# Spreading softmax factors by broadcast transfers, and pooling in chunks of 512 tokens through the attention of dilation 1

## The edit

The factors of a head are computed on 32 partitions, from statistics that are stored by token order, and stored as f32; a transfer with a partition broadcast then writes 256 tokens of all three factors to all 128 partitions (tiles fb, two buffers), and the DVE multiplies from there (FIN, eight per head). Results of dilations 4 and 16 are written as bf16 over the f32 sums that they came from (ys is a view of nums). The pooling is done in 16 chunks of 512 tokens, one every two or three pairs. The halo keys of the four heads of dilation 1 are projected in one step (KH). The first slab of the output projection orders its products so that those of late parts come last, and the slots and waits of its weight loads are changed.

```diff
     for j in range(3):
         fill.update(spread(head_groups(1, j + 1), [8 * j + n for n in (0, 0, 1, 1, 2, 3, 4, 5, 6)]))
-    fill.update(spread(head_groups(0, 0), (24, 25, 26, 27, 28, 31, 32, 33, 34)))
+    fill.update(spread([("KH",)] + head_groups(0, 0), (23, 24, 25, 26, 27, 31, 32, 33, 34)))
     for j in range(4):
         extra[8 * j + 10] = [("ST", 1, j)]
     order += attention_order(1, fill, extra)
-    order += [("V", 0, b) for b in range(17)]
+    order += [("V", 0, 0), ("UH",)] + [("V", 0, b) for b in range(1, 17)]
 
...
-        fill.update(spread(head_groups(0, j + 1), [8 * j + n for n in (0, 0, 1, 1, 2, 3, 4, 5, 6)]))
-    for j in range(4):
-        extra.setdefault(8 * j + 10, []).append(("ST", 0, j))
+        fill.update(spread(head_groups(0, j + 1), [8 * j + n for n in (0, 0, 1, 2, 3, 4, 5, 6)]))
+    for j in range(3):
+        extra.setdefault(8 * j + 9, []).append(("ST", 0, j))
         extra.setdefault(8 * j + 12, []).append(("FAC", j))
-        for q in range(4):
-            extra.setdefault(8 * j + 14 + q, []).append(("FB", j, q))
-    pool = {
-        24: [("UH",), ("U", 3, 0)], 25: [("U", 3, 1)], 26: [("U", 3, 2)], 27: [("U", 3, 3)],
-        28: [("U", 2, 0), ("POST", 3, 0)], 29: [("POST", 3, 1), ("MIX", 3, 0)],
-        30: [("U", 2, 1), ("POST", 3, 2), ("MIX", 3, 1)], 31: [("POST", 3, 3), ("MIX", 3, 2)],
-        32: [("U", 2, 2), ("MIX", 3, 3)], 33: [("U", 2, 3)],
-        34: [("U", 1, 0), ("POST", 2, 0)], 35: [("U", 1, 1), ("POST", 2, 1), ("MIX", 2, 0)],
-        36: [("U", 1, 2), ("POST", 2, 2), ("MIX", 2, 1)], 37: [("U", 1, 3), ("POST", 2, 3), ("MIX", 2, 2)],
-        38: [("U", 0, 0), ("MIX", 2, 3), ("POST", 1, 0)], 39: [("U", 0, 1), ("POST", 1, 1), ("MIX", 1, 0)],
-        40: [("U", 0, 2), ("POST", 1, 2), ("MIX", 1, 1)], 41: [("U", 0, 3), ("POST", 1, 3), ("MIX", 1, 2)],
-        42: [("MIX", 1, 3), ("POST", 0, 0), ("POST", 0, 1), ("MIX", 0, 0), ("POST", 0, 2), ("MIX", 0, 1),
-             ("POST", 0, 3), ("MIX", 0, 2), ("MIX", 0, 3)],
-    }
-    for k in range(24, 36):
-        fill.setdefault(k, []).extend(pool[k])
+        for e in range(8):
+            extra.setdefault(8 * j + 15 + 3 * e // 4, []).append(("FIN", j, e))
+    extra.setdefault(33, []).append(("ST", 0, 3))
+    extra.setdefault(36, []).append(("FAC", 3))
+    for e in range(8):
+        extra.setdefault(38 + e // 4, []).append(("FIN", 3, e))
+
+    for n, k in enumerate((2, 5, 7, 10, 13, 15, 18, 21, 23, 26, 29, 32, 33, 34, 35, 36)):
+        c, q = 3 - n // 4, n % 4
+        fill.setdefault(k, []).append(("U", c, q))
+        extra.setdefault(k + 1, []).append(("POST", c, q))
+        extra.setdefault(k + 2, []).insert(0, ("MIX", c, q))
     order += attention_order(0, fill, extra)
-    for k in range(36, 43):
+    for k in range(36, 42):
         order += extra.get(k, [])
-        order += pool[k]
+        order += fill.get(k, [])
     return order
...
     gbc_d = din("gbc_in", [4, 128, D])
     out_d = nc.dram_tensor("out", [NT, D], F32, kind="ExternalOutput").ap()
     num_d = nc.dram_tensor("num_d", [2, 4, 128, NT], F32, kind="Internal").ap()
-    stat_d = nc.dram_tensor("stat_d", [3, 4, 2, 16, 128], F32, kind="Internal").ap()
-    f_d = nc.dram_tensor("f_d", [4, 9, NT], BF16, kind="Internal").ap()
+    stat_d = nc.dram_tensor("stat_d", [4, 2, 3, NT], F32, kind="Internal").ap()
+    f_d = nc.dram_tensor("f_d", [4, 3, NT], F32, kind="Internal").ap()
...
             nums = [sb(sx, f"nums{i}", [128, 2, 512], F32) for i in range(2)]
-            yb = sb(sx, "yb", [128, 3, 512], BF16)
-            cal = sb(sx, "cal", [128, 2, 3, 128], F32)
-            frow = [sb(sx, f"frow{i}", [32, 512], BF16) for i in range(2)]
+            fb = [sb(sx, f"fb{i}", [128, 3, 256], F32) for i in range(2)]
+            y0 = [sb(sx, f"y0_{i}", [128, 512], BF16) for i in range(2)]
+
+        ys = [n[:, :, :].bitcast(BF16)[:, :, 0:512] for n in nums]
         wr[1] = sb(st, "wr1", [128, 8192], BF16)
         with ExitStack() as sx:
             k2 = [sb(sx, f"k2_{j}", [128, 16, 2, 128], BF16) for j in range(2)]
...
-                elif s[0] == "FB":
-                    _, j, q = s
-                    if (j, q) == (0, 0):
-                        pe.wait_ge(const_pool.sem, const_pool.when("s"))
-                    pe.wait_ge(frow_in[q % 2].sem, frow_in[q % 2].when((j, q)))
-                    for g in range(3):
-                        bk = group(s + (g,))
-                        pe.matmul(bk[:, :], sel[:, g, :], frow[q % 2][:, :], start=True, stop=True
-                                  ).then_inc(fill.sem, fill.tick(s + (g,)))
+                elif s[0] == "KH":
+                    wv = slab(s)
+                    bk = group(s)
+                    for j in range(4):
+                        for kc in range(KC):
+                            t = pe.matmul(bk[:, j * 128:(j + 1) * 128], wv[:, kc, j * 128:(j + 1) * 128],
+                                          xnH[:, kc, 384:512], start=(kc == 0), stop=(kc == KC - 1))
+                    t.then_inc(fill.sem, fill.tick(s))
...
+
+            def out_first(b, wv):
+
+                key = ("out", 0, 0, b)
+                bk = group(key)
+                for kk in OUT_K:
+                    if (b, kk) == (0, OUT_K[0]):
+                        pe.wait_ge(mix0_in.sem, mix0_in.when())
+                    elif kk == 7 and b % 2 == 0:
+                        pe.wait_ge(fin_dve.sem, fin_dve.when((3, b // 2)))
+                    elif (b, kk) == (0, 0):
+                        pe.wait_ge(copy_act.sem, copy_act.when(("MIX", 0, 3)))
+                    t = pe.matmul(bk[:, :], hnT[:, kk, b * 128:(b + 1) * 128], wv[:, kk, :],
+                                  start=(kk == OUT_K[0]), stop=(kk == OUT_K[-1]))
                 t.then_inc(fill3.sem, fill3.tick(key))
 
...
                         pe.wait_ge(mix_in[b].sem, mix_in[b].when(tt))
-                    elif (a, b) == (0, 0):
-                        pe.wait_ge(mix0_in.sem, mix0_in.when())
-                        pe.wait_ge(copy_act.sem, copy_act.when(("MIX", 0, 3)))
-                    if a == 0 and tt == 0 and b % 4 == 0:
-                        pe.wait_ge(fin_dve.sem, fin_dve.when((3, b // 4, 2)))
                     wv = slab3(("out", tt, a))[:, :].rearrange("p (a b) -> p a b", a=KC)
-                    by_token(("out", tt, a, b), hnT[:, :, b * 128:(b + 1) * 128], b, wv, KC)
+                    if tt == 0 and a == 0:
+                        out_first(b, wv)
+                    else:
+                        by_token(("out", tt, a, b), hnT[:, :, b * 128:(b + 1) * 128], b, wv, KC)
                     if a == 3 and b >= 2:
...
-                    _, c, m = s
-                    u = (u0, u1)[pool_no[c] % 2]
-                    if pool_no[c] >= 2:
-                        sc.wait_ge(post_dve.sem, post_dve.when((c + 2, 3)))
+                    n = pool_no[s[1:]]
+                    if n >= 2:
+                        sc.wait_ge(post_dve.sem, post_dve.when(pool_at[n - 2]))
+                    elif n == 0:
+                        sc.wait_ge(fill.sem, fill.when(("UH",)))
                     sc.wait_ge(fill.sem, fill.when(s))
-                    sc.copy(u[:, 16 + 512 * m:528 + 512 * m], bank[place[s]][:, :]).then_inc(copy_act.sem, copy_act.tick(s))
+                    sc.copy(u[n % 2][:, 16:528], bank[place[s]][:, :]).then_inc(copy_act.sem, copy_act.tick(s))
...
-                elif s[0] == "FB":
-                    _, j, q = s
+                    t.then_inc(fac_dve.sem, step("end"))
+                elif s[0] == "FIN":
+
+
+                    _, j, e = s
+                    q, c0 = e // 2, e % 2 * 256
+                    ve.wait_ge(fb_in[e % 2].sem, fb_in[e % 2].when((j, e)))
+                    ve.wait_ge(num_act.sem, num_act.when((0, j, 3)))
                     ve.wait_ge(nums_in[q % 2].sem, nums_in[q % 2].when((j, q)))
-                    ve.wait_ge(num_act.sem, num_act.when((0, j, 3)))
                     direct = j == 3 and q < 2
-                    if direct:
-                        ve.wait_ge(fin_dve.sem, fin_dve.when((2, 3, 2)))
-                    elif (j, q) != (0, 0):
-                        prev = (j, q - 1) if q else (j - 1, 3)
-                        if prev in ((3, 1),):
-                            prev = (2, 3)
-                        ve.wait_ge(y_out.sem, y_out.when(prev))
-                    for g in range(3):
-                        src = num0[j % 2][:, q * 512:(q + 1) * 512] if g == 0 else nums[q % 2][:, 2 - g, :]
-                        dst = hnT[:, 4 + 4 * g + j, q * 512:(q + 1) * 512] if direct else yb[:, g, :]
-                        ve.wait_ge(fill.sem, fill.when(s + (g,)))
-                        ve.tensor_tensor(out=dst, in0=src, in1=bank[place[s + (g,)]][:, :], op=ALU.mult
-                                         ).then_inc(fin_dve.sem, fin_dve.tick((j, q, g)))
+                    if direct and e == 0:
```

(179 more changed lines are left out.)

123 lines of the change are left out of this document (36 added, 87 removed).

## The computation

```python
xn = rms_norm(h, norm_mix_g[i])
proj = xn @ w_in[i]                       # (B,S,5120): u_pool | q | k | v
# pooling: windows 2, 4, 8, 16, each on 128 channels
outs.append((c[:, 1:] - prev) / cnt - uf[..., sl])       # trailing mean minus token
mixed = jnp.einsum('bsgc,gcd->bsgd', pooled, pool_w)     # then * pool_scale
# attention: 12 heads of 128; (window, dilation) (128,1), (512,4), (2048,16), 4 heads each
logits = jnp.where(mask, scores + bias, NEG_INF)
m = jnp.max(logits, axis=-1, keepdims=True)
den = jnp.sum(jnp.exp(logits - m), axis=-1, keepdims=True)
out = (jnp.exp(logits - m) @ v) / den;  lse = m + jnp.log(den)
# each group's output is weighted by its share of the denominators over the groups
alpha = softmax(stack(lses, axis=2), axis=2)
y_attn = (stack(outs, axis=2) * alpha[..., None])
h = h + concatenate([y_pool, y_attn]) @ w_out[i]
h = h + (silu(hn @ w_gate[i]) * (hn @ w_up[i])) @ w_down[i]
h = h + sigmoid(rms_norm(h, g) @ w_ple_gate[i]) * (p[i] @ w_ple_proj[i])
y = rms_norm(h, final_norm_g)
```

## The kernel as it stood

| what | us |
|---|---|
| median of 3 runs | 3412.65 (3403.52 to 3756.23) |
| the profiled execution's own time | 3405.81 |
| its span, slowest core | 3404.8 |
| spans of the 8 cores | 3372.9 to 3404.8 |
| PE busy | 3184.3 (94%) |
| DVE busy | 942.4 (28%) |
| ACT busy | 609.0 (18%) |
| first product of the output projection in the chain of work that ended last | 1002.0 |

### One profiled run, no edit

One profiled execution on the slowest core, in us unless ns is written; L12 is line 12 of the kernel. 1 busy time (PEld: TensorE's weight loads), 2 busy tenths in 40 slices (PEclk: granted clock), 3 DMA queues, 4 the chain that ended last, 5 costly groups with the idle time before them and its releaser, 6 DMA issues.

```text
span 3404.8 us, 41442 instructions; the slowest of 8 cores (3372.9 to 3404.8 us)
## 1 busy us (share of the span) xinstructions
PE 3184.3 (94%) x16060; PEld 1513.8 (44%) x16060; DVE 942.4 (28%) x1293; ACT 609.0 (18%) x1101; POOL 262.7 (8%) x295
## 2 busy tenths in 40 slices
PE   5999999996679999999999998989999999999988
PEld 2545555443224444444444443444444444444443
DVE  3452514244552221121121133522210210210335
ACT  3441413222211200000000022312000000000123
POOL 3310000000000000000000010300000000000002
PEclk9999999997789999999999998999999999999989
DMA  8443822304559437455456354993375554553542
GB/s 211 135 121 52 123 37 45 68 5 72 96 143 176 68 50 107 74 86 75 62 87 88 52 87 78 213 194 63 50 106 80 79 77 68 87 83 58 87 78 99
DMA packets 248810, 308.25 MB, mean 91 GB/s; under 512 B 24960, under 2 KB 227888, under 8 KB 240560
## 3 DMA queue, kind: packets, MB, share of 16 engines
q0 software_dynamic: 193616, 204.67, 40.1%
q1 hardware_dynamic: 55008, 100.94, 10.6%
HBM read 469.27 MB, written 32.59 MB: 147 GB/s over the span
## 4 chain that ended last, share of the span: by engine, by line
PE 89%; DMA 6%; DVE 2%; issue 1%; SPq 1%; ACT 1%; POOL 0%; another core or an unknown queue 0%; DVEq 0%; ACTq 0%; POOLq 0%
PE bank L780 36%; PE bank L728 30%; PE bank L623 11%; PE bank L641 7%; DMA mix_d<-yb 1%; DMA wr<-w_in 1%; DMA frow<-f_d 1%; PE bank L707 1%; DMA hnT<-mix_d 1%; PE bank L742 1%; PE bank L606 1%; DMA pb<-pc 1%; SPq L1482 1%; PE bank L673 1%; PE bank L661 1%
## 5 line engine op out<-in xcount | busy, mean ns | idle before, releaser
L780 PE MATMUL bank<-hnT,wr 128*128 128x512 bf16 x5632 | 1217.5, 379 | 3.9 <-ACT hnT L928 3.9
L780 PEld LDWEIGHTS bank<-hnT,wr 128*128 128x128 bf16 x5632 | 550.8, 98 | 667.2 <-issue 4.1
L728 PE MATMUL bank<-wr,act 128*128 128x512 bf16 x2816 | 610.7, 379 | 0.0
L728 PE MATMUL bank<-wr,hnT 128*128 128x512 bf16 x2048 | 459.1, 384 | 17.3 <-DMA hnT<-mix_d 10.0
L938 ACT ACTIVATE sg<-bank 128x512 f32<-128x512 f32 x240 | 143.3, 597 | 1709.5 <-PE bank L780 1535.4
L1188 DVE TENSOR_TENSOR act<-sg,bank 128x512 bf16<-128x512 f32 x176 | 121.0, 687 | 1094.7 <-PE bank L780 1094.7
L728 PEld LDWEIGHTS bank<-wr,act 128*128 128x128 bf16 x2816 | 275.1, 98 | 329.9
L623 PE MATMUL bank<-xnT,wr 128*128 128x512 bf16 x1792 | 408.9, 382 | 9.7 <-DVE xnT L987 6.7
L1155 DVE TENSOR_TENSOR h<-bank,h 128x512 f32<-128x512 f32 x320 | 220.7, 692 | 586.3 <-PE bank L728 531.0
L728 PEld LDWEIGHTS bank<-wr,hnT 128*128 128x128 bf16 x2048 | 202.0, 99 | 263.3 <-issue 31.0
L623 PEld LDWEIGHTS bank<-xnT,wr 128*128 128x128 bf16 x1792 | 175.1, 99 | 203.8 <-issue 17.3
(11 more groups left out here) (107 smaller groups left out, 1442.3 us busy)
## 6 DMA issues: line engine op xcount, KB each, us to landing
wr<-w_gate POOLq DMA_DIRECT2D x22, 2048.0 KB, 17.8
wr<-w_up POOLq DMA_DIRECT2D x22, 2048.0 KB, 26.2
wr<-w_down POOLq DMA_DIRECT2D x24, 1536.0 KB, 16.3
x<-xh SPq DMA_DIRECT2D x32, 1024.0 KB, 6.1
wr<-w_in POOLq DMA_DIRECT2D x10, 2048.0 KB, 22.0
wr<-w_out POOLq DMA_DIRECT2D x8, 2048.0 KB, 31.6
wr<-w_pg POOLq DMA_DIRECT2D x8, 2048.0 KB, 26.7
out<-h SPq DMA_DIRECT2D x16, 1024.0 KB, 4.8
```

Source lines behind the costliest of these rows:

```text
L728: t = pe.matmul(bk[:, :], src[:, kk, :], wv[:, kk, :], start=(kk == 0), stop=(kk == nk - 1))
L780: t = pe.matmul(bk[:, :], wv[:, kc, (fl % 4) * 128:(fl % 4 + 1) * 128], hnT[:, kc, s * 512:(s + 1) * 512], start=(kc == 0), stop=(kc == KC ...
```

## A guess before measuring

PE was taken to bound most of the kernel, but waits behind DMA and DVE the attention of dilation 1. 110 us gained minus 45 us given back made 65 us: 3405 - 65 = 3340 us, range 3295 to 3385 us.

## Measured

The kernel now needs 2.7% more time.

The changed kernel took 3499.8 us (median of 4 executions, 3487.25 to 3529.2), the kernel before 3412.65 us in the same comparison (median of three executions, 3403.52 to 3425.05). The ratio of the two is put at 1.027 with a 95% interval of 1.0228 to 1.0311: slower by 2.7%. The profiled execution took 3499.6 us, its span is 3498.4 us on the slowest core (core 5). In some executions the cores of one die ran at a lower granted clock and took some per cent longer; these are left out everywhere, and of a profile taken in one only the cores of the other die are used.

What follows compares the result with a forecast made beforehand.

Steps and rivals of the forecast that it cites:

- 110 us given free: Whole kernel: nearly all of 82 us of PE waits, plus an estimated 30 us from factor products and clock.
- 45 us given back: Estimated part of the gain lost to added transfers and the DVE behind them, with two buffers and two pairs of slack.
- 82.0 us of PE waits: Attention of dilation 1: PE waits for factor rows (47.2 us), pooled sums (10.5, 10.3) and banks (7.1, 6.9), nearly all freed.
- A head's transfers need about 45 us: Per head: about 6.8 MB at about 150 GB/s, more time than the PE needs for its part of a head.
- The DVE stands in order behind them, and its bias additions with it: In the heads: DVE work, bias additions included, queues behind the transfers; part of the estimated 45 us given back.
- two buffers and two pairs: Slack set against DVE waits for a head's transfers, with an estimated 45 us of the gain still given back.
- The other side: Broadcast loads at half rate beside weight transfers, every head waiting about 30 us more on the DVE: about 3430 us; no separate chance.
- the gain of 65 us: Whole kernel: net forecast gain, 110 us minus 45 us, taking 3405 us to 3340 us.
- The clock: Granted clock was 0.68 in a stretch with PE waits; clock and removed factor products together were to give 30 us.

## Looking back

### Why the prediction was wrong

**The main cause.** The kernel became slower because the factors are now spread by transfers that read each row of DRAM 128 times, and because the DVE takes the multiplications that wait for them in order. With 30 of the 32 factor loads left out the kernel took as long as before (ratio 0.9981, 0.9962 to 0.9999), against 1.027 with them; from the first to the fourth store of factors its slowest core then needed 173.5 us instead of 254.5 us. With as many bytes read from 384 different rows of x those three heads needed 201.1 us, and one execution took 3437.8 us against 3499.8 us. So the repeated row makes up half to two thirds of the loss (53 of the 81 us on these cores, 36 of 74 us by the medians of the cores); the rest goes with the loads and their bytes. That x was not written just before, as the factors were, is the one difference that is not taken apart.

**The sum.** Predicted were 110 us given free and 45 us given back. With 30 of the 32 loads left out the time was 3407.6 us (median), 0.2% less than before, so hardly any of the 110 us is there; and the loads cost about 92 us (3499.8 - 3407.6) in place of 45.

**Removing the factor products from the PE: right as a mechanism, without the effect.** The forecast was that 82.0 us of PE waits would be given free. The waits for factor rows did vanish, and in the 83 us up to the first factor load the PE worked for 76.88 us, with pooling chunks between the pairs. But the sum took each old wait as time that ends when its line goes. Behind each stood a chain of statistics, factors, sums and stores that still has to run for every head. It moved from the PE to the DVE, and from there back to the PE through the pooled sums: 129.1 us of PE waits at the product that mixes a pooling chunk, where 82.0 us had stood in all. Even with two factor loads in place of 32 the PE waited 62.4 us there and 58.8 us ahead of the output projection, and no gain was left. This is the first step that failed. Which link of the chain holds those waits, results that are stored over their sums above all, stays open; no run tried it alone.

**"A head's transfers need about 45 us".** The forecast priced all transfers of a head, broadcast loads too, at about 150 GB/s. That rate was taken from loads of sums, which read different rows in longer pieces (2 KB against 1 KB). For two quarters of sums, 1.05 MB, it had 6.89 us; a factor load of 0.39 MB landed in 11.9 us (median), and between 787 and 960 us the transfer engines were busy for 0.78 of the time and moved 99 GB/s. From one head's store of factors to the next took 70.7 to 95.2 us, where it had been 55.6 to 73.3 us. This is the second step that failed, 92 us in place of 45; the price of a broadcast was read from a transfer that was not one.

**"The DVE stands in order behind them, and its bias additions with it".** This was right, and it is how the loss reached the PE: 157.0 us of DVE waits for factor loads, 54.1 us of them one wait in the last head, mostly behind the store of its factors. The slack that the forecast set against it, two buffers and two pairs, was far too small for waits of up to 18 us at one multiplication, one after the other.

**The other side.** The strongest way to a slower kernel, broadcast loads at half the rate beside weight transfers and about 30 us more in every head, named the right cause and a time of 3430 us. That is 90 us above the forecast of 3340 us, close to the 92 us that the loads cost; its time fell short because it kept the gain of 65 us. Its reason was not the one found: the loads were slow with no weights beside them. Between 784 and 808 us, where factor loads and a few stores ran alone, a packet took 0.226 us, against 0.061 us in the same stretch with other rows.

**The clock.** 30 us were to come from the products taken out and from the clock. It came out the other way: the granted clock was 0.71 from 787 to 960 us, with the PE busy for 69.65 of 173 us, below the 2.4 GHz level for much of that time. Over the whole stage, to the first product of the output projection, it was 0.83 before (699 to 1002 us) and 0.74 after (704 to 1097 us).

**What the prediction did not look at: the end of the stage.** Before, pooling projections ran while the last head's factors were stored, loaded and applied, at 968.8, 975.8, 981.3 and 989.0 us in the trace. Now pooling is over by 1034 us, and the PE stands still for 62.9 us. One of those projections before, and the last pooling product and the first product behind it after (start, length, what):

```profile
981.33 3.63 PE L707 MATMUL bank<-xnT,wr 128*128 128x512 bf16 x16
```

```profile
1033.83 0.38 PE L704 MATMUL bank<-pooled,poolw 128*128 128x512 bf16 x1 [1.22 <-DVE pooled L1131]
1097.07 22.18 PE L731 MATMUL bank<-wr,hnT 128*128 128x512 bf16 x96 [62.86 <-DMA hnT<-mix_d]
```

The step from the last store of factors to the output projection grew by only 11.8 us; what is new is that nothing covers it. Issuing the loads of h later, issuing the store of factors before other loads, or leaving out the last head's loads left 59 to 75 us of waits in this place, in one form or another, and took 3488.62 to 3499.36 us. That pooling in its old place would cover them is read from the two traces; it was not run.

### What to carry to other kernels

Price a partition broadcast from DRAM by a transfer that is one: the bytes written grow by the number of partitions, and pieces that all read one row can cost several times what pieces from different rows do (here 0.258 us against 0.057 us). A wait that moves from one engine to another in-order engine is only gone if nothing that the first engine needs stands behind it on the second. And where filler work is moved out of a chain's end, look at what that chain then stands beside.

### What the hardware showed that was not expected

A piece of about 1 KB took 0.226 us of an engine where loads read each row for all 128 partitions, and 0.061 us where like loads read different rows, with some stores among both (0.258 us and 0.057 us in stretches with hardly any). The Trainium skill, "DMA: Bandwidth & Descriptors", section "Specifications", gives 512 bytes as the least transfer that reaches line rate. The second number does not speak against that: 16 engines at 0.061 us for 1.13 KB (2.30 MB in 2036 packets) would move about 296 GB/s, an estimate. At 0.226 us for 1.03 KB (1.17 MB in 1134 packets) they would move about 73 GB/s, an estimate too, though the pieces are as large; here the measurement decides. The two runs differ in the source alone, rows of factors read 128 times against different rows of x.

A small transfer also waited long: the store of 24 KB of factors took 2.31 us of the chain in the first head and 32.41 us in the last, where h, the third slab and mix_d moved 260 GB/s. Issued ahead of the mix_d loads in its own queue, it landed in 5.7 us, with h and the slab still under way (248 GB/s from 1028 to 1050 us); issued behind them, but with h and the slab held back, it took 10.74 us. So the wait of 32.41 us took both, the loads ahead of it in its queue and those beside it.
